# Mean of squares in two TensorE products, and a final norm of gain first, root second, stored in three pieces

## The chip, the cores and the metric

The kernel runs on one core of a Trainium2 chip. The metric is the device time of one launch in microseconds, as the median of several runs. The core has TensorE (PE) for matrix products, VectorE (DVE), ScalarE (ACT) and GpSimd (POOL) for elementwise work, SyncE (SP) for issuing transfers, and 16 DMA engines that move data between HBM and the on-chip SBUF. Products land in the eight banks of PSUM.

## The reference, cut to what matters

Two blocks of two layers each run one after the other over 256 tokens of width 1024; a second stream of 256 tokens goes along in the first block, and 16 meta tokens stand ahead of the 256 in the second. Between all the mixing and feed-forward parts stands a root-mean-square norm:

```python
def rms_norm(x, gain=None):                       # first block, and the same as rmsnorm in the second
    xf = x.astype(jnp.float32)
    y = xf * lax.rsqrt(jnp.mean(xf * xf, axis=-1, keepdims=True) + EPS)
...
x = x + 0.5 * mx[2] * swiglu(modulate(rms_norm(x), mx[0], mx[1]), w1, w3, w2)      # ffn1
x = x + mx[5] * (mix_x @ w_out)                                                    # out1
x = x + 0.5 * mx[8] * swiglu(modulate(rms_norm(x), mx[6], mx[7]), w1, w3, w2)      # ffn2
...
h = h + mix @ w_out                               # out2, second block
h = h + (silu(hn @ w_gate) * (hn @ w_up)) @ w_down    # ffn, second block
...
h = rmsnorm(h, final_norm)                        # after the last layer
return h[:, N_META:]
```

So ten times a residual sum `x` is finished and the mean of its squares is needed, for each token over its 1024 values; the last time is the final norm, whose result is the output.

## The kernel before

**Layout.** Activations lie transposed: the 1024 features are 8 chunks (`KC = 8`) of 128 partitions, and the tokens are columns. `resid` holds the running sum, 8 chunks by 16 + 512 columns. Weights come as a stream of 512 KB units, 8 blocks of 128x128 each, which SP loads into a ring of six; ACT rounds each unit to its high part (`ring_high`, L1382) and DVE subtracts to get the low part (`ring_low`, L1884). Every linear product is three PE products (L810 to L812): high weight by high input, high weight by low input, low weight by high input, all in the reduced format fp32r. Where `wide_units` holds, high and low inputs stand side by side and two products do (L817, L818).

**The mean.** When a product for chunk `d` of a residual sum is ready in a bank, DVE adds it into `resid` (`add` in `residual`, L2076 and L2078), ACT squares the chunk (`square`, L1403) and DVE adds the square into `sumsq` (`sum_squares`, L1925). Chunk 0 is squared straight into `sumsq`, the others into the two halves of `squares` by turns (`d % 2`). After chunk 7, PE multiplies `sumsq` by a 128x128 matrix of 1/1024 (`mean_square`, L824). This one product sums over the partitions and hands every partition the mean. It is in full fp32; the trace shows it as two instructions of PE. ACT makes the inverse root by Ln and Exp (`root_of_mean`, L1389 and L1392).

**The order around it.** Each engine has its own hand-written order and waits on semaphores; nothing is scheduled by a planner. The steps that use the mean are of three kinds:

- Four boundaries are done in two column groups of 256 (streams x and z): behind `ffn1` of layers 0 and 1, behind `out1` of layer 0 and behind `ffn2` of layer 0. The last two or three chunks (`late`) are produced group by group. PE takes the mean of group 0 five products into group 1 (L1007), and the mean of group 1 inside the next stage, after chunk 2 of its first units (L891). DVE then runs `norm`: for each chunk, x times scale times root (L1950), from which ACT (L1430) and DVE (L1959) or POOL (L632) make the high and low parts that PE multiplies next. The DVE order is written in `residual`, from L2108 on: the additions of group 1 stand between the norms of group 0.
- Five boundaries have one group, and the root is applied late: the next stage multiplies unnormed values, and DVE scales its results. PE takes the mean after chunk 3 of the next stage's first units (L895).
- The last one, behind `ffn` of layer 1, ends the kernel: there is no more work for PE. DVE makes the output chunk by chunk (L2626), each time `resid` times gain times root, into `xf` (`x_place` in the trace); SP stores chunks 0 to 3 when four are done and chunks 4 to 7 when all are (L605), 512 KB each.

That is 14 calls of `mean_square`: eight in the first kind, five in the second, one in the last.

## Time and profile before

| what | us |
|---|---|
| median of three runs | 2393.43 |
| the three runs | 2393.42, 2393.43, 2395.51 |
| the profiled execution | 2393.11 |
| its span in the trace | 2390.9 |
| outside the span | 2.2 |
| PE busy | 2357.6 (99% of the span) |
| DVE busy | 1538.4 (64%) |
| ACT busy | 1011.5 (42%) |

The busy time of PE overlaps itself, since matmuls are pipelined: how long one takes from the stream is the distance from its start to the start of the next, not its length. Starts are therefore the thing to read in the rows of PE. A row with "x2" is two instructions in a row. Times within the trace count from the start of the span.

### The profile page before, as it was taken

The page shows a single profiled execution, that of the slowest core. Times are in us where ns is not written, and L with a number is a line of the kernel's source. Part 1 is how long each engine was busy: PE and PEld are TensorE (multiplying, and loading weights), DVE is VectorE, ACT ScalarE, POOL GpSimd, SP SyncE. Part 2 cuts the span into 40 slices and gives each one's busy share as a digit, 9 for nine tenths or more (in the row PEclk, how much of TensorE's full clock was granted, in tenths as well). Part 3 has the DMA queues.
Part 4 walks back from the last instruction along what each step waited for, and adds up shares of the span by engine and source line. Part 5 has one row for each costly group of instructions (what it writes and reads, how often), then busy time and mean ns, then how long its engine had stood idle before and what let it go on. Part 6 is the DMA issues. An engine that isn't in the chain of part 4 may idle for free.

```text
span 2390.9 us, 36502 instructions
## 1 busy us (share of the span) xinstructions
PE 2357.6 (99%) x14394; PEld 2043.4 (85%) x14394; DVE 1538.4 (64%) x2617; ACT 1011.5 (42%) x1690; POOL 407.9 (17%) x425
## 2 busy tenths in 40 slices
PE   9999999999999999999999999999999999999998
PEld 6888888777888888888888877999889999999887
DVE  5888765874698865523323586666677665667874
ACT  5222234645522223422223455545455444446653
POOL 2221211240222221111011131121000220000110
PEclk9999999999999999999999999999999999999999
DMA  9566542112367664222233222555434555434553
GB/s 352 194 211 210 177 158 91 63 54 92 117 219 236 239 220 159 89 97 97 97 97 97 91 71 81 185 182 189 161 115 134 176 175 173 149 119 155 186 193 132
DMA packets 97864, 360.75 MB, mean 151 GB/s; under 512 B 11024, under 2 KB 11792, under 8 KB 96544
## 3 DMA queue, kind: packets, MB, share of 16 engines
q1 hardware_dynamic: 75744, 272.84, 34.0%
q0 software_dynamic: 21952, 85.59, 10.1%
q8 instruction: 115, 1.88, 0.3%
q14 instruction: 53, 0.43, 0.1%
HBM read 357.34 MB, written 1.05 MB: 150 GB/s over the span
## 4 chain that ended last, share of the span: by engine, by line
PE 92%; DVE 3%; ACT 2%; issue 1%; DMA 1%; POOL 0%; DVEq 0%; ACTq 0%; POOLq 0%
PE bank L810 25%; PE bank L812 25%; PE bank L811 25%; PE bank L817 6%; PE bank L818 3%; PE bank L1162 1%; PE bank L1132 1%; PE bank L1150 1%; PE bank L1184 1%; DVE ring_low L1884 1%; ACT ring_high L1382 1%; DMA arena<-w_mod_first_dram 1%; PE bank L1111 0%; PE bank L1072 0%; PE bank L1331 0%
## 5 line engine op out<-in xcount | busy, mean ns | idle before, releaser
L1884 DVE TENSOR_TENSOR ring_low<-ring,ring_high 128x1024 fp32r<-128x1024 f32 x520 | 640.2, 1232 | 483.3 <-ACT ring_high L1382 481.4
L810 PE MATMUL bank<-x_parts,ring_high 128*128 128x512 f32 (+2 forms) x2308 | 800.3, 347 | 4.3 <-POOL x_parts L632 2.2
L1382 ACT ACTIVATE ring_high<-ring 128x1024 fp32r<-128x1024 f32 x520 | 547.7, 1054 | 586.9 <-PE bank L812 543.9
L812 PE MATMUL bank<-x_parts,ring_low 128*128 128x512 f32 (+2 forms) x2308 | 786.9, 341 | 0.0
L811 PE MATMUL bank<-x_parts,ring_high 128*128 128x512 f32 (+2 forms) x2308 | 785.6, 340 | 0.0
L810 PEld LDWEIGHTS bank<-x_parts,ring_high 128*128 128x128 f32 x2308 | 435.3, 189 | 70.8 <-issue 14.4
L812 PEld LDWEIGHTS bank<-x_parts,ring_low 128*128 128x128 f32 x2308 | 435.4, 189 | 47.4
L811 PEld LDWEIGHTS bank<-x_parts,ring_high 128*128 128x128 f32 x2308 | 435.8, 189 | 46.9 <-issue 1.0
L642 POOL TENSOR_TENSOR hidden_parts<-fresh,hidden_parts 128x512 fp32r<-128x512 f32 (+2 forms) x132 | 204.9, 1552 | 1006.4 <-ACT hidden_parts L1516 1006.4
L1897 DVE CUSTOM_DVE_ANT_0 mod_products<-mod_ring,csilu 128x1024 bf16<-128x1024 f32 x224 | 302.0, 1384 | 35.3 <-DMA mod_ring<-w_mod_dram 34.1
L810 PE MATMUL bank<-hidden_parts,ring_high 128*128 128x512 f32 (+2 forms) x814 | 280.9, 345 | 0.5 <-POOL hidden_parts L642 0.5
L812 PE MATMUL bank<-hidden_parts,ring_low 128*128 128x512 f32 (+2 forms) x814 | 280.1, 344 | 0.0
L811 PE MATMUL bank<-hidden_parts,ring_high 128*128 128x512 f32 (+2 forms) x814 | 280.1, 344 | 0.0
L810 PEld LDWEIGHTS bank<-hidden_parts,ring_high 128*128 128x128 f32 x814 | 153.6, 189 | 19.1 <-POOL hidden_parts L642 0.9
L811 PEld LDWEIGHTS bank<-hidden_parts,ring_high 128*128 128x128 f32 x814 | 153.6, 189 | 18.2
L812 PEld LDWEIGHTS bank<-hidden_parts,ring_low 128*128 128x128 f32 x814 | 153.5, 189 | 18.0
L1505 ACT ACTIVATE act_out<-bank 128x512 f32<-128x512 f32 x66 | 39.5, 599 | 264.0 <-PE bank L812 264.0
L817 PE MATMUL bank<-x_parts,ring_high 128*128 128x512 f32 x352 | 123.2, 393 | 0.0
L817 PE MATMUL bank<-hidden_parts,ring_high 128*128 128x512 f32 x308 | 106.9, 392 | 0.0
L810 PE MATMUL bank<-early_parts,ring_high 128*128 128x258 f32 x352 | 99.9, 284 | 0.0
L812 PE MATMUL bank<-early_parts,ring_low 128*128 128x258 f32 x352 | 99.3, 282 | 0.0
L811 PE MATMUL bank<-early_parts,ring_high 128*128 128x258 f32 x352 | 99.3, 282 | 0.0
(267 smaller groups left out, 2760.0 us busy)
## 6 DMA issues: line engine op xcount, KB each, us to landing
ring<-stream_dram SPq DMA_DIRECT2D x517, 512.0 KB, 3.4
mod_ring<-w_mod_dram POOLq DMA_DIRECT2D x128, 512.0 KB, 4.5
arena<-w_mod_first_dram POOLq DMA_DIRECT2D x8, 1024.0 KB, 11.9
ring<-stream_dram POOLq DMA_DIRECT2D x3, 512.0 KB, 10.8
arena<-na_bias_dram POOLq DMA_DIRECT2D x2, 768.0 KB, 11.9
mod_ring<-consts_dram POOLq DMA_DIRECT2D x1, 1076.0 KB, 5.4
resid<-x_dram POOLq DMA_DIRECT2D x2, 512.0 KB, 6.0
resid<-ctx_dram POOLq DMA_DIRECT2D x2, 512.0 KB, 7.2
```

Of the source, the lines that this page charges most:

```text
L642: pool.tensor_tensor(lo[:, f], fresh[:, f % 2, 0:n], hi[:, f].bitcast(F32), ALU.subtract).then_inc(*made("hidden_low", tag, h, f))
L810: pe.matmul(out, w[0][:, b], xh, start=start, stop=False)
L811: pe.matmul(out, w[0][:, b], xl, start=False, stop=False)
L812: return pe.matmul(out, w[1][:, b], xh, start=False, stop=stop)
L817: pe.matmul(bank.rearrange("p (k n) -> p k n", k=2), w[0][:, b], both, start=start, stop=False)
L818: return pe.matmul(bank[:, 0:NX], w[1][:, b], high, start=False, stop=stop)
L1132: mm = pe.matmul(out, pr["q"][r, q:q + nq], pr["k"][r, 0:NZ if twin else nk], start=not fox, stop=True, skip_group_check=nq < P)
L1150: mm = pe.transpose(p[0:rows, kt * P:kt * P + nq], probs[0:nq, b, e, kt * P:kt * P + rows], cst(C_IDENT, nq, nq))
L1382: act.activation(high[:, i % SPLIT], ring[:, u % LOADED], ACT.Copy).then_inc(high_parts, 1)
L1505: act.activation(act_out[:, f % 2, 0:n], p[:, 0:n], ACT.Silu).then_inc(*made("silu", tag, h, f, frees=("gate", tag, h, f)))
L1884: dve.tensor_tensor(low[:, u % LOADED], ring[:, u % LOADED], high_f[:, i % SPLIT], ALU.subtract).then_inc(low_parts, 1)
L1897: dve.tensor_tensor_reduce(junk[:, s], mod_ring[:, n % MOD_RING], csilu[:, s], 1.0, 0.0, ALU.mult, ALU.add, mod[:, l, s, j:j + 1]).then_in ...
```

## The change

Three edits:

1. `mean_square` makes two accumulating products into the same bank. The first multiplies `sumsq` with chunks 0 to 6 in it; the second multiplies the square of chunk 7 straight from `squares`. DVE's addition of the square of chunk 7 is gone, at all 14 places.
2. In the last stage (`ffn`, layer 1) ACT writes `resid` times gain into `xf` after it has squared each chunk. DVE then multiplies `xf` by the root in place, in three instructions over 4, 3 and 1 chunks, in place of eight instructions of one chunk.
3. SP stores each of the three pieces (512, 384 and 128 KB) when it is ready, in place of two halves.

```diff
+STORES = [(0, 4), (4, 7), (7, 8)]
...
-            for g in range(2):
-                sp.wait_ge(*when("final_norm", (g + 1) * KC // 2 - 1))
-                cols = slice(g * KC * NX // 2, (g + 1) * KC * NX // 2)
-                sp.dma_start(A["out"][:, cols], xf[:, cols]).then_inc(*made("out_stored", g, by=16))
-            sp.wait_ge(*when("out_stored", 1))
+            for i, (c0, c1) in enumerate(STORES):
+                sp.wait_ge(*when("final_norm", i))
+                cols = slice(c0 * NX, c1 * NX)
+                sp.dma_start(A["out"][:, cols], xf[:, cols]).then_inc(*made("out_stored", i, by=16))
+            sp.wait_ge(*when("out_stored", len(STORES) - 1))
...
             def mean_square(tag, g):
                 a, b = norm_cols(tag, g)
-                pe.wait_ge(*when("sumsq", *sum_key(tag, KC - 1, g)))
-                pe.matmul(take("mean", tag, g)[:, 0:b - a], cst(C_ONESD), sumsq[:, a:b], start=True,
-                          stop=True).then_inc(*made("mean", tag, g))
+                p = take("mean", tag, g)[:, 0:b - a]
+                pe.wait_ge(*when("sumsq", *sum_key(tag, KC - 2, g)))
+                pe.matmul(p, cst(C_ONESD), sumsq[:, a:b], start=True, stop=False)
+                pe.wait_ge(*when("resid_squares", *sum_key(tag, KC - 1, g)))
+                pe.matmul(p, cst(C_ONESD), squares[:, (KC - 1) % 2, a:b], start=False, stop=True).then_inc(
+                    *made("mean", tag, g))
...
+                            if tag == ("ffn", 1):
+                                act.activation(xf[:, d * NX:(d + 1) * NX], resid[:, d, META:META + NX], ACT.Identity,
+                                               scale=small[:, S_FINAL + d:S_FINAL + d + 1]).then_inc(
+                                                   *made("final_gained", d))
...
-                    sum_squares(tag, KC - 1, "all")
...
-                sum_squares(tag, KC - 1, 0)
...
-                sum_squares(tag, KC - 1, 1)
...
             dve.wait_ge(*when("rstd", (("ffn", 1), 0)))
-            for c in range(KC):
-                dve.scalar_tensor_tensor(xf[:, c * NX:(c + 1) * NX], resid[:, c, META:META + NX],
-                                         small[:, S_FINAL + c:S_FINAL + c + 1], rstd[:, 0, 0:NX],
-                                         ALU.mult, ALU.mult).then_inc(*made("final_norm", c))
+            for i, (c0, c1) in enumerate(STORES):
+                dve.wait_ge(*when("final_gained", c1 - 1))
+                x = xf[:, c0 * NX:c1 * NX].rearrange("p (c n) -> p c n", n=NX)
+                dve.tensor_tensor(x, x, rstd[:, 0:1, 0:NX].broadcast_to([P, c1 - c0, NX]), ALU.mult).then_inc(
+                    *made("final_norm", i))
```

PE at the mean of group 1 behind `out1` of layer 0, in the middle of the first units of `ffn2`. Before:

```order
L812 MATMUL bank<-x_parts,ring_low 128x256
L824 MATMUL bank<-sumsq,const 128x256
L810 MATMUL bank<-x_parts,ring_high 128x256
L811 MATMUL bank<-x_parts,ring_high 128x256
L812 MATMUL bank<-x_parts,ring_low 128x256
```

and now, with the lines numbered one or two higher:

```order
L813 MATMUL bank<-x_parts,ring_low 128x256
L826 MATMUL bank<-sumsq,const 128x256
L828 MATMUL bank<-squares,const 128x256
L811 MATMUL bank<-x_parts,ring_high 128x256
L812 MATMUL bank<-x_parts,ring_high 128x256
```

One product more stands between the weight products; the same holds at the 13 other places, of which three have 272 columns and the rest 256.

DVE at the same boundary, before (the additions into `sumsq` are L1925, the norms L1950 and L1959):

```order
L1959 SCALAR_TENSOR_TENSOR x_parts<-arena,mod,x_parts 128x256
L2078 SCALAR_TENSOR_TENSOR resid<-bank,mod,resid 128x256
L1925 TENSOR_TENSOR sumsq<-sumsq,squares 128x256 x2
L1950 SCALAR_TENSOR_TENSOR arena<-resid,mod,rstd 128x256 x2
L1959 SCALAR_TENSOR_TENSOR x_parts<-arena,mod,x_parts 128x256
```

and now:

```order
L1964 SCALAR_TENSOR_TENSOR x_parts<-arena,mod,x_parts 128x256
L2083 SCALAR_TENSOR_TENSOR resid<-bank,mod,resid 128x256
L1933 TENSOR_TENSOR sumsq<-sumsq,squares 128x256
L1955 SCALAR_TENSOR_TENSOR arena<-resid,mod,rstd 128x256 x2
L1964 SCALAR_TENSOR_TENSOR x_parts<-arena,mod,x_parts 128x256
```

One addition is gone from between the last residual sum and the norm of chunk 4 of group 0.

DVE at the end of the program, before:

```order
L2067 SCALAR_TENSOR_TENSOR resid<-bank,resid 128x256
L2070 SCALAR_TENSOR_TENSOR resid<-bank,resid 128x256
L1925 TENSOR_TENSOR sumsq<-sumsq,squares 128x256
L2076 TENSOR_TENSOR resid<-resid,bank 128x256
L1925 TENSOR_TENSOR sumsq<-sumsq,squares 128x256 x2
L2626 SCALAR_TENSOR_TENSOR x_place<-resid,small,rstd 128x256 x8
```

and now:

```order
L2072 SCALAR_TENSOR_TENSOR resid<-bank,resid 128x256
L2075 SCALAR_TENSOR_TENSOR resid<-bank,resid 128x256
L1933 TENSOR_TENSOR sumsq<-sumsq,squares 128x256
L2081 TENSOR_TENSOR resid<-resid,bank 128x256
L1933 TENSOR_TENSOR sumsq<-sumsq,squares 128x256
L2630 TENSOR_TENSOR x_place<-x_place,rstd 128x1024
L2630 TENSOR_TENSOR x_place<-x_place,rstd 128x768
L2630 TENSOR_TENSOR x_place<-x_place,rstd 128x256
```

The last addition into `sumsq` is gone, and three instructions stand for eight. On ACT, an Identity with the gain now follows each of the eight squares of this stage, the last one between the square of chunk 7 and Ln.

## Rows read from the trace of the kernel before

**Rows 1.** The page: busy time of PE, DVE and ACT, and the chain that ended last.
```profile
PE 2357.6 (99%) x14394; PEld 2043.4 (85%) x14394; DVE 1538.4 (64%) x2617; ACT 1011.5 (42%) x1690; POOL 407.9 (17%) x425
...
PE 92%; DVE 3%; ACT 2%; issue 1%; DMA 1%; POOL 0%; DVEq 0%; ACTq 0%; POOLq 0%
```
**Rows 2.** Timeline of PE behind ffn1: start, us, engine, line, operation.
```profile
387.11 0.59 PE L824 MATMUL bank<-sumsq,const 128*128 128x256 f32 x2
387.35 0.47 PE L810 MATMUL bank<-hidden_parts,ring_high 128*128 128x256 f32 x1
387.66 0.28 PE L811 MATMUL bank<-hidden_parts,ring_high 128*128 128x256 f32 x1
387.77 0.28 PE L812 MATMUL bank<-hidden_parts,ring_low 128*128 128x256 f32 x1
```
**Rows 3.** Timeline of PE: full fp32 products one behind the other, in a mixing stage.
```profile
569.31 1.88 PE L1111 MATMUL bank<-squares,const 128*128 128x512 f32 x4
571.03 1.89 PE L1105 MATMUL bank<-dft,x_place 128*128 128x256 f32 x8
572.85 0.44 PE L1162 MATMUL bank<-arena 128*64 128x256 f32 x2
```
**Rows 4.** Stretch, us, then busy PE, PEld, DVE, ACT, POOL; clock, DMA share, GB/s.
```profile
600.00:640.00 40.00, 38.00 (x296) 36.23 (x295) 23.70 (x44) 22.85 (x44) 8.35 (x9) 1.00 0.22 70
970.00:1003.00 33.00, 31.81 (x253) 30.68 (x253) 20.60 (x40) 18.97 (x39) 7.85 (x8) 1.00 0.15 54
386.00:411.00 25.00, 25.00 (x235) 23.54 (x234) 16.88 (x33) 16.03 (x34) 7.69 (x8) 1.00 0.25 85
```
**Rows 5.** What PE waited for, 600 to 640 us: total, times, longest.
```profile
PE bank L810 <- POOL x_parts L632: 1.1, 3, 0.4
PE bank L824 <- DVE sumsq L1925: 0.6, 1, 0.6
```
**Rows 6.** Timeline behind out1 of layer 0: the mean of group 0 and the root.
```profile
611.67 0.59 PE L824 MATMUL bank<-sumsq,const 128*128 128x256 f32 x2
...
612.30 0.47 ACT L1389 ACTIVATE rstd<-bank,eps_one 128x256 f32<-128x256 f32 x1 [1.29 <-PE bank L824]
```
**Rows 7.** Timeline of DVE and POOL at the same boundary, ten microseconds later.
```profile
620.98 0.42 DVE L1925 TENSOR_TENSOR sumsq<-sumsq,squares 128x256 f32<-128x256 f32 x1
621.55 0.72 DVE L1925 TENSOR_TENSOR sumsq<-sumsq,squares 128x256 f32<-128x256 f32 x1 [0.16 <-ACT squares L1403]
622.20 0.87 DVE L1950 SCALAR_TENSOR_TENSOR arena<-resid,mod,rstd 128x256 f32<-128x256 f32 x2
...
621.03 0.96 POOL L632 TENSOR_TENSOR x_parts<-arena,x_parts 128x256 fp32r<-128x256 f32 x1 [2.10 <-ACT arena L1433]
```
**Rows 8.** The chain that ended last, from the square of chunk 7 on: start, us, what.
```profile
2381.92 0.42 ACT squares L1403
...
2382.37 0.44 DVE sumsq L1925
...
2382.85 0.71 PE bank L824 x2
...
2383.59 0.48 ACT rstd L1389
```
**Rows 9.** Timeline of DVE and SP at the end of the program.
```profile
2381.81 0.99 DVE L1925 TENSOR_TENSOR sumsq<-sumsq,squares 128x256 f32<-128x256 f32 x2
2384.55 3.26 DVE L2626 SCALAR_TENSOR_TENSOR x_place<-resid,small,rstd 128x256 f32<-128x256 f32 x8 [1.75 <-ACT rstd L1392]
...
2386.24 1.93 SPq L605 DMA_DIRECT2D out_dram<-x_place  x2
```
**Rows 10.** DMA, 2386 to 2391 us in 40 slices; then the issues there.
```profile
DMA  0000000057999979997008999999799500000000
...
out_dram<-x_place SPq DMA_DIRECT2D x2, 512.0 KB, 2.6
```
**Rows 11.** A group of DVE by shape: busy us, mean ns, idle before.
```profile
L1884 DVE TENSOR_TENSOR ring_low<-ring,ring_high 128x1024 fp32r<-128x1024 f32 x520 | 640.2, 1232 | 483.3 <-ACT ring_high L1382 481.4
```

More of the change, by code:

```diff
@@ L1926, in sum_squares @@
                     *made("sumsq", tag, d, g))
-                if g == "all" and d == KC - 1:
-                    for k in range(2):
-                        ev.table[("sumsq", tag, d, k)] = ev.table[("sumsq", tag, d, g)]
             def low_part(tag, out, c, n, whole):
```

## The prediction

> **What bounds the kernel now.** I read the page first: PE is busy 99% of the span and carries 92% of the chain that ended last, DVE is busy 64% and ACT 42% [rows 1]. Whatever is added to PE's stream therefore costs its full length, unless PE would have waited right behind it. Whatever leaves DVE is worth something only where PE, or the end of the kernel, waits for DVE. So each of the 14 calls has to be placed: where is PE full, and where does it wait. Second, the timeline of PE around a mean, for the price of one product [rows 2, 3]. Third, the busy time by stretch and the waits of PE at the grouped boundaries [rows 4, 5], with the timelines of the engines that it waits for [rows 6, 7]. Last, the chain and the transfers at the end, where PE has nothing more to do and each saved step counts [rows 8 to 10].
>
> **The price of one mean product.** In the stream behind ffn1 the product (L824, two instructions) starts at 387.11, the next product (L810) at 387.35 and the one after (L811) at 387.66; two weight products of this width are 0.11 to 0.12 apart (387.66 to 387.77) [rows 2]. So from 387.11 to 387.66 are 0.55 us, of which 0.12 are L810's own: one mean product takes 0.43 us of PE. Part of this could be the change from full fp32 to fp32r and back, which a second product beside the first wouldn't pay again. Full fp32 products that follow each other show that it isn't: two of 512 columns (L1111, x4) take 569.31 to 571.03, 0.86 each, which is 0.43 for 256 columns; four of 256 columns (L1105, x8) take 571.03 to 572.85, 0.455 each with the change at their end [rows 3]. I take 0.43 for 256 columns, and 0.43 x 272 / 256 = 0.46 for the three of 272. What it could cost less: 0.24, the distance from L824 to L810 alone [rows 2]. What it could cost more: if the second product had to wait until the first has left the array before it adds to the same bank, the remainder of a product's 0.59 over its 0.24 [rows 2], 0.35, comes on top: 0.78. L1105 adds in pairs into one bank and doesn't show this [rows 3].
>
> **Eight calls in four grouped boundaries.** The stretch behind ffn1 of layer 0 shows PE busy 25.00 of 25.00 us [rows 4], and so does that of layer 1: no wait to hide in. Two products each: 4 x 0.43 = +1.72. That the mean and so the root comes 0.43 later costs nothing more, since PE itself is later by as much.
>
> Behind out1 and ffn2 of layer 0 PE waits: busy 38.00 of 40 and 31.81 of 33 us [rows 4]; in the first the waits are for low parts that POOL makes (L632) and for `sumsq` itself [rows 5]. These follow DVE's norm, so DVE's sequence sets the pace there, and there the edit counts twice. First it loses: the mean of group 0 starts at 611.67 without a wait, and ACT sits idle 1.29 us until it is there, at 612.30 [rows 6]. With two products Ln starts 0.43 later, and the whole chain of norms with it. Then it gains: between the addition for chunk 6 (620.98) and the norm of chunk 4 (622.20) stands the addition for chunk 7. Without it the norm can start 0.33 after 620.98 (its 0.42 less the overlap by which DVE's rows follow each other), in place of 1.22: 0.89 earlier. But that addition took 0.72 where its neighbour took 0.42, with POOL's L632 (621.03 to 621.99) beside it [rows 7]. This slowdown of 0.30 comes from the neighbour, not from the operation, and I expect the norm that moves up into its place to take it over. So the gain is 0.89 - 0.30 = 0.59, and the chain ends 0.43 - 0.59 = -0.16 against before. PE catches up with it in its later waits: after its two longer means it is up to 0.86 late, and the waits here are 2.0 and 1.2 us. Two such boundaries: -0.32. Bounds: if the norm doesn't take over the slowdown, 2 x (0.43 - 0.89) = -0.92; if nothing of the waits gives way, 4 x 0.43 = +1.72.
>
> **Five calls in single-group boundaries.** The mean stands in the middle of PE's stream, the root is needed only when a bank is scaled much later, and PE waits for neither. 2 x 0.43 + 3 x 0.46 = +2.24. DVE's five additions less are worth nothing, DVE being ahead there.
>
> **The end.** Step by step against the chain [rows 8]. The mean: DVE's two additions run from 2381.81 to 2382.80, the second 2382.37 on [rows 8, 9], so the first, 0.42 long, ends at 2382.23; with 0.04 of issue the first product starts at 2382.27. The square of chunk 7 is ready at 2382.34, ahead of the second product. The two take 0.71 + 0.43 = 1.14, to 2383.41, in place of 2382.85 + 0.71 = 2383.56: only 0.15 gained, since the product takes the time that the addition took. ACT's new Identity stands behind the square; if it takes the square's 0.42 [rows 8] it ends at 2382.76, ahead of Ln at 2383.44: hidden behind PE.
> The norm: DVE's eight instructions run 3.26 from 2384.55 to 2387.81, one each 0.40. A product of 1024 columns takes 1.23 (L1884, the same form in other tiles) [rows 11]; with 0.42 for 256 columns [rows 7] that is 0.15 + 1.05 per 1000 columns, so 0.96 for 768. With overlaps of 0.08 the three end at 1.23 + 0.88 + 0.34 = 2.45: 0.8 less.
> The stores: the first issue was at 2386.24, 1.69 behind the start of DVE [rows 9]; now it comes at 1.25. In the slices of 0.125 us, data flows from slice 8 (2387.0) to 18, stops for two, and flows from 21 (2388.6) to 31 (2390.0): about 1.35 us of data each, a gap of 0.2, the first data 0.85 behind the issue, and 0.9 from the last data to the end of the span [rows 10]. The next issues come 0.88 and 1.2 behind the first, faster than data flows, so the queue never runs dry: data begins at 2384.40 + 1.25 + 0.85 = 2386.50 and ends 2.7 later, at 2389.2, in place of 2390.0. The end gains 0.8: 0.15 from the mean, 0.45 from the earlier issue, 0.2 from the gap. Bounds: 0, if the shorter rows of the third store cost what the gap gives and the first comes no earlier; 1.5, if the mean gained the whole addition (0.48) and the last piece of 128 KB landed with less behind it.
> The one wait that is added on SP, for the third piece, has nothing behind it but the end.
> The Trainium skill speaks against the third store: "DMA: Bandwidth & Descriptors", "Anatomy of one DMA — SWDGE (gpsimd) path", puts a fixed 2.0 us on every DMA, and its "Rules for kernel authors" say to coalesce. The two stores here each took 2.6 us to land, but the data of the second began 0.2 behind that of the first [rows 10], so this part runs side by side; by the page's sum taken in series the end would be 2 us later, by the rows it is hidden.
>
> **The sum.** 1.72 - 0.32 + 2.24 - 0.8 = +2.8 us. On the profiled execution's 2393.11 that is 2395.9; the median is 0.3 above that execution, so 2396.3, which is 0.12% slower. The ACT work added (eight Identities) lies in ACT's idle time (42% busy); were that cover gone, each would delay the high part of a weight unit by some 0.4, eight of them 3.4 in all. A measurement of this kernel can tell some 0.2% (4.8 us) from no change.
>
> **The rivals.**
> *A: the second product drains the first.* The mechanism on the slow side, at `mean_square`: a product costs 0.78, not 0.43. Against it: L1105. PE: 9 products at full boundaries and singles x 0.78 = 7.0 and a little for columns, two chains at +0.78 - 0.59, the end -0.8 + 0.35: +7.0 in all, 2400.4. It decides (over +4.8) from about 0.6 a product.
> *B: the chain doesn't give way.* Each of the four calls at out1 and ffn2 costs its 0.43: +4.8, 2398.3. For it: POOL paces some of the waits. Against: POOL waits for the norm.
> *C: almost free.* The product shares weights and bank with its neighbour and costs 0.24, and the norm doesn't inherit POOL's slowdown: 9 x 0.24 + 2 x (0.24 - 0.89) - 0.8 = +0.1, 2393.5. Rows 3 speak against it.
> *D: the end gives nothing*, because the stores are bound otherwise: +3.6, 2397.1.
> *E: stores in series.* The mechanism in this kernel: the third data begins only when the second has landed, 0.9 + 0.85 behind its data: +2.8 + 1.7 = +4.5, 2397.9. The gap of 0.2 between the two stores of before speaks against it [rows 10]. The fixed cost of the Trainium skill's page, "DMA: Bandwidth & Descriptors", taken in series, would be this case.
> *F: DVE shortened pays wherever a norm is made*, and the end gains 1.5: +2.8 - 0.6 - 0.7 = +1.5, 2394.9.
>
> **How the numbers follow.** Forecast 50%, F 12%, D 10%, B 9%, C 7%, A 5%, E 3%, and 4% for what I don't see, on either side. The forecast's own range is 2395.0 to 2397.6. The range of 8 in 10 takes in F, D and part of B: 2394.0 to 2398.4. Faster by over 0.2% needs -4.8, which no case reaches: 0.02. Slower by over 0.2% is A, a half of B, a third of E and the unseen: 0.12. The same: 0.86.
>
> **What would show it.** In the trace after: 56 instructions of mean products in place of 28, and about 1.7 us of PE in place of 0.9 at each boundary's two calls. PE behind ffn1 later by 0.86 than before; behind out1 and ffn2 no later than it came in. No wait of PE for `sumsq` or `squares` over 0.2. At the end from the last linear product to Ln 2.0 where it was 2.15, three DVE rows of 1.23, 0.96 and 0.42, data without a gap. A PE distance from the first to the second product over 0.5 would mean A; a gap ahead of the third store's data E; PE later by 0.8 behind out1 B.

## The result, and the profile after

The changed kernel takes 2398.11 us (median of 15 runs, 2396.00 to 2400.01) against 2393.42 us for the kernel before in the same session (15 runs, 2391.55 to 2395.51): ratio 1.0021, 95% interval 1.0015 to 1.0028, that is 4.7 us slower. The forecast was 2396.3 us, +2.8, and no difference that a measurement can tell. The time lies inside the stated range (2394.0 to 2398.4), near its upper end; the kernel is slower by 1.7 times the forecast, and measurably so. The execution that was profiled took 2398.5 us (span 2396.3), against 2393.11 (span 2390.9) before.

In the kernel after, the weight products stand at L811 to L813 (before L810 to L812), the wide ones at L818 and L819 (L817 and L818), the mean at L826 and L828, the norm at L1955, the addition of squares at L1933, DVE's last products at L2630, the stores at L606.

The page of the kernel after: busy time of each engine, and the chain that ended last. They answer to [rows 1].

```profile
PE 2363.7 (99%) x14422; PEld 2048.6 (85%) x14422; DVE 1533.9 (64%) x2598; ACT 1014.7 (42%) x1698; POOL 409.0 (17%) x425
...
PE 92%; DVE 3%; ACT 2%; issue 1%; DMA 1%; POOL 0%; DVEq 0%; ACTq 0%; POOLq 0%
```

PE has 28 more instructions and is busy 6.1 us longer, 0.7 more than the whole difference of the two spans (5.4). DVE is busy 4.5 us less, which bought nothing by itself.

PE's timeline behind ffn1 of layer 0, kernel after (start, us, engine, line, operation). It answers to [rows 2].

```profile
387.19 0.59 PE L826 MATMUL bank<-sumsq,const 128*128 128x256 f32 x2
387.62 0.59 PE L828 MATMUL bank<-squares,const 128*128 128x256 f32 x2
387.87 0.47 PE L811 MATMUL bank<-hidden_parts,ring_high 128*128 128x256 f32 x1
388.17 0.28 PE L812 MATMUL bank<-hidden_parts,ring_high 128*128 128x256 f32 x1
```

The second product starts 0.43 behind the first, and the product behind them follows after 0.25, as it did before. The price of a mean product is 0.43 us, as forecast.

To see where the rest went, the same product of PE was looked up in both traces, one after another, and the difference of the two start times was followed through the program. It steps up at the boundaries, and at three more places:

| place | forecast, us | trace after minus trace before, us |
|---|---|---|
| ffn1 of layer 0 and 1 | +1.72 | +0.86 and +0.86 |
| out1 and ffn2 of layer 0 | -0.32 | +0.01 and +0.02 |
| five single-group boundaries | +2.24 | +2.29 |
| 1640 to 1700 us, no boundary | 0 | +1.0 |
| 751 us, a wait for POOL | 0 | +0.40 |
| 2073 us, a wait for DVE | 0 | +0.3 |
| the end | -0.8 | -0.55 |

The boundaries make 4.04 where 3.64 was forecast; the rest of the 5.4 are steps of 0.1 to 0.2 of either sign. What was not in the sum at all, and is larger than any other difference, is the fourth row. Two products, 232 products apart, of the kernel before and then of the kernel after:

```profile
1648.14 0.28 PE L818 MATMUL bank<-hidden_parts,ring_low 128*128 128x256 f32 x1
...
1688.36 0.28 PE L818 MATMUL bank<-hidden_parts,ring_low 128*128 128x256 f32 x1
```
```profile
1650.98 0.28 PE L819 MATMUL bank<-hidden_parts,ring_low 128*128 128x256 f32 x1
...
1691.97 0.28 PE L819 MATMUL bank<-hidden_parts,ring_low 128*128 128x256 f32 x1
```

By the start times, which the trace holds to the nanosecond, the same 232 products take 40.21 us before and 40.98 after. PE waits for nothing there and the granted clock is 1.00 in both, as the stretch from 1645 to 1700 us shows, before and after (PE busy, clock, DMA share, GB/s; of the products that read `hidden_parts`):

```profile
1645.00:1700.00 55.00, 55.00 (x335) 1.00 0.54 181
```
```profile
1645.00:1700.00 55.00, 55.00 (x320) 1.00 0.55 180
```

Products of 512 and 256 columns take turns there. From the start of a 512-column product to the next start are 231.5 ns on the mean before and 236.7 after. After, the distances repeat every six instructions: 236, 113, 233, 117, 241, 120 ns, 1060 in all. Before, they stay within 230 to 233 and 112 to 118 ns, and six instructions take 1040 on the mean. The stretch holds 154 such pairs of products, each 6.6 ns longer, about 1.0 us.

DVE and POOL at out1 of layer 0, kernel after. It answers to [rows 7].

```profile
622.27 0.41 DVE L1933 TENSOR_TENSOR sumsq<-sumsq,squares 128x256 f32<-128x256 f32 x1
622.31 0.95 POOL L633 TENSOR_TENSOR x_parts<-arena,x_parts 128x256 fp32r<-128x256 f32 x1 [2.10 <-ACT arena L1437]
622.60 1.35 DVE L1955 SCALAR_TENSOR_TENSOR arena<-resid,mod,rstd 128x256 f32<-128x256 f32 x2
```

The norm starts 0.33 behind the addition for chunk 6, as forecast (1.22 before), but its two instructions take 1.35 where they took 0.87: the first of them takes 0.95 in place of 0.47, beside POOL's L633. The norm inherits 0.48 of slowdown from its neighbour, not 0.30. What PE waits for, 600 to 642 us (it answers to [rows 5]):

```profile
PE bank L811 <- POOL x_parts L633: 1.1, 3, 0.4
PE bank L811 <- DVE x_parts L1964: 0.2, 1, 0.2
```

The wait of 0.6 for `sumsq` is gone and the three waits for POOL are what they were, since POOL's parts are as late as PE is.

The end of the kernel after: PE's last linear product, the additions, the mean, the root, DVE's products and the stores; then 2391.5 to 2396.5 us of DMA in 40 slices, and the issues. They answer to [rows 8 to 10].

```profile
2387.11 0.28 PE L813 MATMUL bank<-hidden_parts,ring_low 128*128 128x256 f32 x1
...
2387.77 0.42 DVE L1933 TENSOR_TENSOR sumsq<-sumsq,squares 128x256 f32<-128x256 f32 x1
2387.88 0.42 ACT L1407 ACTIVATE squares<-resid 128x256 f32<-128x256 f32 x1 [6.62 <-DVE resid L2081]
2388.21 0.49 ACT L1539 ACTIVATE x_place<-resid,small 128x256 f32<-128x256 f32 x1
2388.33 0.67 PE L826 MATMUL bank<-sumsq,const 128*128 128x256 f32 x2 [0.94 <-DVE sumsq L1933]
2388.84 0.59 PE L828 MATMUL bank<-squares,const 128*128 128x256 f32 x2
2389.47 0.47 ACT L1393 ACTIVATE rstd<-bank,eps_one 128x256 f32<-128x256 f32 x1 [0.78 <-PE bank L828]
...
2390.43 2.43 DVE L2630 TENSOR_TENSOR x_place<-x_place,rstd 128x1024 f32<-128x1024 f32 x3 [2.24 <-ACT rstd L1396]
2391.68 1.71 SPq L606 DMA_DIRECT2D out_dram<-x_place  x3
```
```profile
DMA  0000000098979998997999999988970000000000
...
out_dram<-x_place SPq DMA_DIRECT2D x1, 512.0 KB, 2.7
out_dram<-x_place SPq DMA_DIRECT2D x1, 384.0 KB, 2.9
out_dram<-x_place SPq DMA_DIRECT2D x1, 128.0 KB, 2.9
```

The Identity is hidden, the first issue comes 1.25 behind the start of DVE's products and the data flow without a gap, all as forecast. Two things are not. Ln starts 2.36 behind the last linear product, 0.08 earlier than before (2.44), where the forecast had 0.15; its "2.0 where it was 2.15" doesn't count from this product. And from the first issue to the end of the span it is 4.58 us, hardly less than before (4.61), though the gap is gone.

### The profile page after: what moved, and what is told of

Same layout as the page of the kernel before. It is cut to its first block, busy times and chain, and to the rows that moved or that the text cites. A ratio compares the mean times of both kernels' runs of the same rounds, so it can differ in the third digit from the quotient of the medians.

```text
span 2396.3 us, 36535 instructions
## 1 busy us (share of the span) xinstructions
PE 2363.7 (99%) x14422; PEld 2048.6 (85%) x14422; DVE 1533.9 (64%) x2598; ACT 1014.7 (42%) x1698; POOL 409.0 (17%) x425
## 4 chain that ended last, share of the span: by engine, by line
PE 92%; DVE 3%; ACT 2%; issue 1%; DMA 1%; POOL 0%; DVEq 0%; ACTq 0%; POOLq 0%
PE bank L811 25%; PE bank L813 25%; PE bank L812 25%; PE bank L818 6%; PE bank L819 3%; PE bank L1166 1%; PE bank L1136 1%; PE bank L1154 1%; PE bank L1188 1%; DVE ring_low L1892 1%; ACT ring_high L1386 1%; DMA arena<-w_mod_first_dram 1%; PE bank L1115 0%; PE bank L1076 0%; PE bank L1335 0%
## 5 line engine op out<-in xcount | busy, mean ns | idle before, releaser
L811 PE MATMUL bank<-x_parts,ring_high 128*128 128x512 f32 (+2 forms) x2308 | 800.1, 347 | 3.9 <-POOL x_parts L633 1.8
L813 PE MATMUL bank<-x_parts,ring_low 128*128 128x512 f32 (+2 forms) x2308 | 786.7, 341 | 0.0
L812 PE MATMUL bank<-x_parts,ring_high 128*128 128x512 f32 (+2 forms) x2308 | 785.4, 340 | 0.0
L811 PEld LDWEIGHTS bank<-x_parts,ring_high 128*128 128x128 f32 x2308 | 435.3, 189 | 70.0 <-issue 14.3
L812 PEld LDWEIGHTS bank<-x_parts,ring_high 128*128 128x128 f32 x2308 | 435.7, 189 | 46.9 <-issue 1.0
L813 PEld LDWEIGHTS bank<-x_parts,ring_low 128*128 128x128 f32 x2308 | 435.1, 189 | 47.4
L811 PE MATMUL bank<-hidden_parts,ring_high 128*128 128x512 f32 (+2 forms) x814 | 280.9, 345 | 0.8 <-POOL hidden_parts L643 0.8
L813 PE MATMUL bank<-hidden_parts,ring_low 128*128 128x512 f32 (+2 forms) x814 | 280.1, 344 | 0.0
L812 PE MATMUL bank<-hidden_parts,ring_high 128*128 128x512 f32 (+2 forms) x814 | 280.1, 344 | 0.0
L811 PEld LDWEIGHTS bank<-hidden_parts,ring_high 128*128 128x128 f32 x814 | 153.6, 189 | 19.5 <-POOL hidden_parts L643 1.2
L812 PEld LDWEIGHTS bank<-hidden_parts,ring_high 128*128 128x128 f32 x814 | 153.6, 189 | 18.2
L813 PEld LDWEIGHTS bank<-hidden_parts,ring_low 128*128 128x128 f32 x814 | 153.5, 189 | 18.0
L818 PE MATMUL bank<-x_parts,ring_high 128*128 128x512 f32 x352 | 123.2, 393 | 0.0
L818 PE MATMUL bank<-hidden_parts,ring_high 128*128 128x512 f32 x308 | 107.9, 395 | 0.0
L811 PE MATMUL bank<-early_parts,ring_high 128*128 128x258 f32 x352 | 99.9, 284 | 0.0
L813 PE MATMUL bank<-early_parts,ring_low 128*128 128x258 f32 x352 | 99.3, 282 | 0.0
L812 PE MATMUL bank<-early_parts,ring_high 128*128 128x258 f32 x352 | 99.3, 282 | 0.0
```

Source lines behind the costliest of these rows:

```text
L811: pe.matmul(out, w[0][:, b], xh, start=start, stop=False)
L812: pe.matmul(out, w[0][:, b], xl, start=False, stop=False)
L813: return pe.matmul(out, w[1][:, b], xh, start=False, stop=stop)
L818: pe.matmul(bank.rearrange("p (k n) -> p k n", k=2), w[0][:, b], both, start=start, stop=False)
```

## The experiments

Two traces can't tell what is the edit and what differs between any two executions, so the edits were taken apart and each part timed beside the kernel before on the same chip. A pair is the two accumulating products of the changed `mean_square`. Kernels that have pairs at some calls only rest on this switch, shown as it stands in the kernel before (e2, e6, e7, e9); e4, e8, e10, e12 and e16 have the same switch in the changed kernel:

```
-                pe.wait_ge(*when("sumsq", *sum_key(tag, KC - 1, g)))
-                pe.matmul(take("mean", tag, g)[:, 0:b - a], cst(C_ONESD), sumsq[:, a:b], start=True, stop=True) ...
+                if not paired(tag, g):
+                    (the two lines above)
+                    return
+                (the two waits and two products of the changed kernel)
...
+                if d == KC - 1 and paired(tag, 0 if g == "all" else g):
+                    return     # sum_squares: no addition for chunk 7
```

**How far two executions differ (e1).** No edit.

> The kernel before, unchanged, timed beside itself. In the two traces the boundaries add 4.0 us and the tail gives 0.5, and some 1.9 us of the profiled difference (0.4 at 751, 0.9 between 1640 and 1690, 0.3 at 2073) has no part of the edit at its place. Theory N (those 1.9 us are drift between executions): this run's trace differs from the first trace of the kernel before by up to about 1 us at such places, in either direction, at the same median within 0.1%. Theory S (the shifted stream makes them): this trace lies on the first one within 0.2 us everywhere.

Measured: 2393.17 us against 2393.52, ratio 0.9997 (0.9988 to 1.0006). Against the first trace of the same kernel, its trace steps 0.2 us down at 751, 1.5 down between 1406 and 1410, and 0.5 up at 2073; between 1640 and 1700 the two have the same shift throughout. Theory N holds for 751 and 2073, and not for the 1.0 us between 1640 and 1700. The largest step is the clock. The stretch of 5 us at 1405, PE busy, granted clock, DMA share, GB/s, first of the kernel before, then of e1:

```profile
1405.00:1410.00 5.00, 4.90 (x39) 0.66 0.01 3
```
```profile
1405.00:1410.00 5.00, 5.00 (x48) 1.00 0.08 13
```

Behind a mixing stage, in which PE waits for DVE twice (2.0 and 0.5 us, the same in both traces), PE runs at 1.2 GHz for some 3.4 us in the one (0.66 granted over 5 us) and at 2.4 in the other: 256-column products stand 213 ns apart in place of 120. That is worth 1.5 us. In the times the mean granted clock shows it too: of the 31 runs of the kernel before beside e5 to e8, the 7 with 0.999 took 2391.35 to 2392.58 us, the 23 with 0.998 a median of 2393.96, the one with 0.997 2395.44.

**Pairs everywhere, end as before (e2), and the end alone (e3, e4).** Edits: e2 `paired` returns True; e3 the Identities, three products and three stores of the change, no pairs; e4 is e3 with

```
+        def paired(tag, g):
+            return tag == ("ffn", 1)
```

> Only the paired mean products, at all 14 calls; end of the kernel as before (eight products of DVE, two stores). Theory P (each call costs what the trace shows at its boundary): the boundaries +4.0, the last call -0.1, so +3.9 us. Theory S (the later stream loses another 1 to 2 us away from the boundaries): +5 to +6. The forecast on record had +3.6 less 0.15, so +3.5.

> Only the end of the kernel is changed: eight Identities on ACT, three products on DVE, three stores; every mean product single, as before. Theory P: -0.45, from the first issue that comes 0.45 earlier, and nothing from the stores, whose last landing in the changed kernel's trace is 4.20 behind the first issue in place of 4.22. The forecast on record had -0.65 (0.45 and a gap of 0.2). Rival: eight Identities of 0.4 to 0.5 us in ACT's stream at the last boundary delay the squares or high parts, and the end gains nothing.

> The pair at the last call alone, with the changed end; the other 13 calls single. Theory P: -0.08 for the mean and -0.45 for the issue, so -0.5 us, and 0.1 from e3. The forecast on record had -0.8. If the pair at the end were worth the whole addition that it removes, 0.48 less than e3.

Measured: e2 2398.66 (1.0020, 1.0011 to 1.0029), +5.1; e3 2392.95 (0.9997, 0.9989 to 1.0006), -0.6; e4 2392.78 (0.9994, 0.9985 to 1.0003), -0.7, all against 2393.52. The end's gain is too small for eleven runs to prove, but the traces place it: from Ln to the first issue 2.21 us in e3, e4 and after, 2.66 before; from the last linear product to Ln 2.44 in e3 as before, 2.36 in e4 and after. So -0.45 and -0.08. The whole loss is in the pairs: e2's steps at the boundaries repeat those of the changed kernel to 0.05 us, and the stretch from 1640 to 1700 has 236.7 ns again, where e1, e3 and e4 have 231.5 to 231.8.

**Is it the number of instructions ahead? (e5)** The wait for the first data is filled with idle products; nine of them are cut in two (`halved` is 7 and 2 in the first two calls).

```
+                for _ in range(2 * halved):
+                    pe.matmul(psum[IDLE_BANK][:, 0:NX // 2], zeros[:, 0:P], zeros[:, 0:NX // 2], start=True, stop=True)
+                for _ in range(count - halved):
```

> The kernel before, in which nine of the 256-column idle products at the start (they only keep PE busy while the first data loads) are issued as two of 128 columns each: the same columns of work, and nine more products in PE's stream ahead of everything. Nine is the number of mean products that the pairs add ahead of 1640 us. Between 1640 and 1700 us the 512-column products follow each other every 231.5 to 231.8 ns in the kernel before and in the three other single-mean traces, and every 236.7 ns in both traces with pairs. Theory A (the spacing there depends on where the instructions stand in the stream): 236.7 here too, and about +0.9 us in that stretch and in the median. Rival C (the pairs themselves, their waits, or the shifted neighbours on DVE and ACT make it): 231.5 to 231.8, and the median of before.

Measured: 2393.67 against 2393.67 (1.0001, 0.9992 to 1.0010), and the 232 products take 1648.89 to 1689.10, 40.21 us. Theory A falls. This kernel has no pair, yet PE's wait at 751 us is longer than in the changed kernel. POOL's timeline and PE's waits from 700 to 780 us, first in e5, then in e1:

```profile
740.91 2.24 POOL L642 TENSOR_TENSOR hidden_parts<-fresh,hidden_parts 128x512 fp32r<-128x512 f32 x1 [7.55 <-ACT hidden_parts L1518]
```
```profile
PE bank L810 <- POOL hidden_parts L642: 1.0, 1, 1.0
```
```profile
740.71 1.29 POOL L642 TENSOR_TENSOR hidden_parts<-fresh,hidden_parts 128x512 fp32r<-128x512 f32 x1 [7.66 <-ACT hidden_parts L1516]
```
```profile
PE bank L810 <- POOL hidden_parts L642: 0.3, 1, 0.3
```

POOL's subtraction at 741 us takes 1.3 to 2.3 us from one trace to the next (1.72 and 1.29 in the two of the kernel before); behind it stands the DMA issue for DVE's next modulation piece, and DVE, ACT, POOL and PE follow. The changed kernel had 2.10 and a wait of 0.8, the kernel before 1.72 and 0.5, and e6 and e7, with pairs, waited only 0.2. The step comes with and without pairs, in both directions, so it is taken as drift and not as part of the edit.

**Which calls cost (e6, e7).**

```
e6: return tag[0] == "ffn1" or len(groups_of(tag)) == 1 and tag != ("ffn", 1)
e7: return tag in (("out1", 0), ("ffn2", 0))
```

> Pairs at the two ffn1 boundaries (four calls) and at the five single-group boundaries only; the end as before. Theory P: 4 x 0.43 and 2.29, so +4.0 us, and up to 0.9 more if the spacing of products between 1640 and 1700 is disturbed here too. Theory that the additions removed from DVE pay elsewhere: less than +3.5.

> Pairs at out1 and ffn2 of layer 0 only (both groups, four calls); the end as before. Theory P, from the trace after: +0.43 and -0.40 at each, so 0.0 at the boundaries, and +0.3 if POOL's low part at 751 us is late again as in both traces with pairs: 0 to +0.3. The forecast on record had -0.3. The rival in which the chain doesn't give way: +1.7.

Measured: e6 2399.22 (1.0024, 1.0014 to 1.0034), +5.5; e7 2394.30 (1.0002, 0.9993 to 1.0011), +0.6, both against 2393.67. In e7's trace PE is 0.43 later behind the first pair of out1 and comes out of the boundary 0.02 later than it went in. One step of e7's trace stands where this kernel has no pair: +0.98 at ffn1 of layer 1, where ACT waited 2.8 us for a weight transfer (1.6 before) and PE 0.4 for `sumsq`; no other trace without a pair there has it. All the loss comes from the nine calls where PE is full. e6 has the 236.7 ns, e7 not. Five calls ahead of 1640 us are pairs in e6, e2 and the changed kernel and in no kernel with the faster spacing so far: four at ffn1, and the one behind out1 of layer 1 at 1516 us. The last is the nearest, and between it and 1700 us PE doesn't wait.

**The call behind out1 of layer 1 (e9, e10, e11, e13, e14).** Edits: e9 `paired` is `tag == ("out1", 1)`; e10 the changed kernel with `paired` as `tag != ("out1", 1)`; the other three have no pair, and at this one call

```
e11: the single mean product issued twice, same operands
e13: issued three times
e14: +  pe.matmul(p[:, 0:2], cst(C_ONESD), sumsq[:, a:a + 2], start=True, stop=True)   ahead of it
```

> One pair only, at the single-group boundary behind out1 of layer 1 (1516 us); all else as before. It is the one call that every trace with 236.7 ns between 1640 and 1700 has as a pair, and every trace with 231.5 to 231.8 as a single product. Theory D (what stands in PE's stream there sets the rhythm in which the products behind it follow each other, up to the next wait): 236.7 ns, so +0.46 for the product and +0.9 for the stretch, +1.4 us. Rival A2 (the number of added instructions ahead, in some other count than e5's): 231.5 to 231.8, since e7 with four more and the kernel before with none show that; +0.5 us.

> The changed kernel with the mean behind out1 of layer 1 as a single product again; 13 pairs and the changed end. Theory D: 231.5 to 231.8 ns between 1640 and 1700, and 1.4 us less than the changed kernel: 4.04 - 0.46 - 0.5, so +3.1 us against before. Rival A2: 236.7 ns stays, +4.0.

> The kernel before with the mean product behind out1 of layer 1 issued twice in a row, with the same operands and no second wait; DVE keeps its addition. If the product itself shifts the rhythm (theory D, the plain form): +0.46 at 1516 and 236.7 ns between 1640 and 1700. If the pair's second wait, or DVE without its addition, does: +0.46 and 231.5 to 231.8 ns.

> The mean product behind out1 of layer 1 issued three times with the same operands, everything else as before. Theory D1 (any added product there brings the slower spacing): 236 ns between 1640 and 1700, +0.9 at 1516 and +0.9 in the stretch. Theory D2 (the spacing follows from the moment, to some nanoseconds, at which the stream starts to run without waits, so another length of the delay can give the faster one back): 231.5 to 231.8 possible; one of the two runs of this call then shows it. The sum at 1516: +0.9 in both.

> Ahead of the single mean product behind out1 of layer 1 stands one more product of 2 columns instead of 256, all else as before. It costs some 0.2 us (the 2-column products at the start stand about 0.15 apart for each of their two instructions). Theory D1: 236 ns between 1640 and 1700. Theory D2: 236 or 231.5, by the length of the delay. If only a full mean product brings the slower spacing, 231.5 to 231.8.

Measured, with the time of the same 232 products; the third column is how much later PE runs behind the call than ahead of it, against the trace of before:

| kernel | what stands at the call | added at 1516, us | 232 products, us | time against before |
|---|---|---|---|---|
| e1, e5, e10 | one product | 0 | 40.21 | 0.9997, 1.0001, 1.0013 |
| e9 | pair | 0.46 | 40.98 | 1.0009 (1.0000 to 1.0018) |
| after | pair | 0.45 | 40.98 | 1.0021 (1.0015 to 1.0028) |
| e11 | same product twice | 0.46 | 40.98 | one run, 2394.94 us |
| e13 | same product three times | 0.86 | 40.21 | one run, 2394.54 us |
| e14 | 2 columns, then one product | 0.23 | 40.21 | one run, 2394.15 us |

The other traces agree: 40.98 in e2, e6 and e15, which have a pair there, 40.21 in before, e3, e4, e7, e8, e12 and e16, which have one product.

e9 is +1.8 us (2395.28 against 2393.51) for one call, where its product costs 0.46. e10, with 13 pairs, is +2.8 us (1.0005 to 1.0022), 1.9 less than the changed kernel had in its own session; 1.4 was expected. Some of both may be the clock of 1406 us: a mean granted clock of 0.999 came in none of e9's 11 runs, in 7 of e10's 11 and in 6 of the 27 of the kernel before. e11 shows that the second wait and DVE's missing addition have no part in it. e13 and e14 decide between D1 and D2: a longer delay and a shorter one both give the fast pattern back, and e14 adds two instructions just as e11 does. So it isn't that work or instructions were added but by how much the stream was moved. In PE's timeline the first block is e11, the slow pattern, the second e13, the third e14, both fast with more work than before:

```profile
1648.86 0.28 PE L818 MATMUL bank<-hidden_parts,ring_low 128*128 128x256 f32 x1
...
1689.85 0.28 PE L818 MATMUL bank<-hidden_parts,ring_low 128*128 128x256 f32 x1
```
```profile
1649.34 0.28 PE L818 MATMUL bank<-hidden_parts,ring_low 128*128 128x256 f32 x1
...
1689.55 0.28 PE L818 MATMUL bank<-hidden_parts,ring_low 128*128 128x256 f32 x1
```
```profile
1648.83 0.28 PE L818 MATMUL bank<-hidden_parts,ring_low 128*128 128x256 f32 x1
...
1689.04 0.28 PE L818 MATMUL bank<-hidden_parts,ring_low 128*128 128x256 f32 x1
```

**Taken out of the changed kernel itself (e17).**

```
                 pe.wait_ge(*when("sumsq", *sum_key(tag, KC - 2, g)))
+                if tag == ("out1", 1):
+                    pe.matmul(p, cst(C_ONESD), sumsq[:, a:b], start=True, stop=True)
                 pe.matmul(p, cst(C_ONESD), sumsq[:, a:b], start=True, stop=False)
```

> The changed kernel with a third, superfluous mean product at the one call behind out1 of layer 1. Theory D2, with e13 (three products there had 231.9 ns): the spacing between 1640 and 1700 falls from 236.7 back to 231.5 to 232, -0.9, for +0.43 at the call: 0.5 us faster than the changed kernel in the trace, with more work; +4.2 us against the kernel before. If the pair sets the slower spacing whatever stands beside it: 236.7, and 0.4 slower than the changed kernel.

Measured: 2397.15 against 2393.59, ratio 1.0017 (1.0008 to 1.0026), +3.6 us where the changed kernel has +4.7. The 232 products take 40.21 us again:

```profile
1650.76 0.28 PE L819 MATMUL bank<-hidden_parts,ring_low 128*128 128x256 f32 x1
...
1690.97 0.28 PE L819 MATMUL bank<-hidden_parts,ring_low 128*128 128x256 f32 x1
```

The trace shows the expected removal, for 0.43 us of work that nobody needs. That the whole kernel comes out 1.1 us nearer to the kernel before than the changed one did fits, but the two intervals overlap; the rows are the proof, not the medians.

**The third store (e15).** The changed kernel with

```
-STORES = [(0, 4), (4, 7), (7, 8)]
+STORES = [(0, 4), (4, 8)]
```

> The changed kernel with two products of 1024 columns and two stores of 512 KB instead of three. In the changed kernel's trace the data of the three stores flow from 0.85 behind the first issue without a gap to 3.63 behind it, and SP goes on 0.57 later, 4.20 in all. Theory P (the third store gave back what it took): the second issue 1.15 behind the first, before the first store's data has ended (2.1), so also without a gap, and SP 4.1 to 4.2 behind the first issue. If the third store pays, 4.3 to 4.4.

The same DMA stretch in e15, 2391.5 to 2396.5 us; its span ends at 2396.0 and its first issue is at 2391.65:

```profile
DMA  0000000099997999799999999899400000000000
...
out_dram<-x_place SPq DMA_DIRECT2D x2, 512.0 KB, 2.8
```

The data begin in slice 8 in both and end in slice 28 with two stores, in slice 29 with three. From the first issue to the end of the span it is 4.33 us, against 4.58 with three stores and 4.61 before; e16, with two stores, has 4.33 again, and the other traces with three have 4.58 to 4.60. The last store lands 3.93 behind the first issue, against 4.19 with three, earlier than either expectation. The gap of the kernel before was worth 0.3 and closes with two stores too, since the second issue comes 1.14 behind the first. The third store took 0.25 of it back. By the start and end times of the packets the data take 2.79 us in all with three stores and 2.73 with two, so 0.06 of the 0.25 are data; the other 0.19 pass between the last data and the end. The one run took 2398.94 us, within the range of the changed kernel's runs: the time alone shows no gain.

**The parts that gain, without those that cost (e8, e12, e16).** e16 is e8 with the two stores of e15.

```
+            return tag == ("ffn", 1) or g == 1 and tag in (("out1", 0), ("ffn2", 0))
```

> Pairs only at group 1 of out1 and ffn2 of layer 0 and at the last call, with the changed end. Theory P: at out1 and ffn2 the norm of chunk 4 starts 0.89 earlier and inherits 0.40, and no 0.43 stands at the head of the chain: -0.45 each; the end -0.5: -1.4 us in all, 2392.0, just under what five rounds tell apart. If the chain of norms isn't what PE waits for, -0.5.

> The kernel of e8 once more, to narrow its interval: pairs at group 1 of out1 and ffn2 of layer 0 and at the last call, with the changed end. From its first trace: -0.5 and -0.6 at the two boundaries and -0.5 at the end, -1.6 us (0.9993); by its first timing -2.2. If that was luck: -0.5 or nothing.

> The kernel of e8 and e12 (pairs at group 1 of out1 and ffn2 of layer 0 and at the last call, products and stores of the changed end) with two stores of 512 KB in place of three. In e15's trace the end comes 0.25 us earlier behind Ln than with three. Expected: e8's and e12's -2.2 and -1.2, mean -1.7, and 0.25 more, so about -2.0 us (0.9992), with 231.5 to 231.8 ns between 1640 and 1700.

Measured: e8 2391.43 against 2393.67 (0.9992, 0.9983 to 1.0001), e12 2392.32 against 2393.51 (0.9996, 0.9987 to 1.0005), e16 2392.18 against 2393.59 (0.9994, 0.9985 to 1.0002). In e8's trace PE comes out of the two boundaries 0.39 and 0.37 us earlier than it went in. The steps of the trace make 0.76 there and 0.55 at the end, so -1.3 with three stores and -1.6 with two. All three medians are below the kernel before, by 2.2, 1.2 and 1.4, but every single interval includes 1, and the unchanged kernel of e1 came out 0.35 lower as well. That e8 shows more than the rows have is in part luck with the clock: 5 of its 11 runs had a mean granted clock of 0.999, against 7 of 31 of the kernel before. A gain of about 1.3 us is what the rows say; the timings agree with it and don't prove it.

## Why the prediction was wrong

**Right: the price of a product.** 0.43 for 256 columns, 0.43 and 0.45 at the two single-group boundaries of that width, 0.47 to 0.48 at the three with 272 columns, and four products at ffn1 in +1.72. Rivals A (draining, 0.78) and C (0.24) fall with the 0.43 between L826 and L828. e6 shows that DVE's removed additions pay nothing where PE is full.

**Wrong in size: the relief at out1 and ffn2.** The forecast had 0.43 - 0.89 + 0.30 = -0.16 each. The 0.43 and the 0.89 stand in the trace as forecast; the inherited slowdown measured 0.48, from 0.87 to 1.35 for the norm's first two instructions. What is inherited isn't a fixed amount but an end. In all 19 traces, each of the 209 additions and norms of 256 columns that DVE starts while one of POOL's low parts runs ends 0.28 to 0.29 us behind the end of that low part: before, 622.27 against 621.99 [rows 7]; after, 623.55 against 623.26. The norm that moves up starts earlier and still can't end earlier than that, so it is slowed by more than the addition was. So +0.02 each and 0.35 more in the sum. Rival B, in which nothing gives way, is not what happened: e7 shows PE coming out 0.02 later than it went in, not 0.86.

**Half right: the end.** The earlier issue gave its 0.45. The mean gave 0.08 and not 0.15: from the first product to Ln are 1.14 us, as forecast, but this first product started 0.56 behind the start of the addition for chunk 6, not 0.46. It came 0.14 behind the end of the addition that it waits for, where the forecast had 0.04. With the end as before the single product also starts 0.14 behind its addition in e6, e7, e9, e11, e13 and e14, and 0.05 behind in before, e1, e3 and e5; which of the two comes, no run explains. The stores gave 0.03 and not 0.2: the gap closed, and the third store took back 0.25 (e15). Rival E, a store's fixed time in series, fell: the slices have no gap. The Trainium skill gives a fixed 2.0 us per DMA ("DMA: Bandwidth & Descriptors", "Anatomy of one DMA — SWDGE (gpsimd) path"), fitted on DMAs that GpSimd issues; these stores are issued by SP, and whatever fixed time they have did not add up in series. The Trainium skill's advice to coalesce many small transfers ("Rules for kernel authors") was right here in direction, at 0.25 us in place of 2. Together the end gave 0.55 of 0.8.

**The step that failed: the sum had no term between the boundaries.** "Whatever is added to PE's stream therefore costs its full length" was taken to mean no more than its length. Behind the mean of out1 of layer 1 PE runs without a wait up to 1700 us, and where the added 0.46 moved it, the wide products of the last 60 us settle into a pattern of 1060 ns for six instructions in place of 1040: 1.0 us more. e9 and e11 bring it with one added product, e10 takes it away, and e13, e14 and e17 don't have it at another length of delay. None of the rivals had this mechanism. So the largest miss, 1.0 us, was put at nothing without a reason; the relief at out1 and ffn2 (0.35) and the end (0.25) were mis-sized beside it. The time fell inside the range by luck: the range was made to take in F, D and part of B, and none of them came. The sum with what was measured is 1.72 + 0.03 + 2.29 + 1.0 - 0.55 = +4.5 us; the timing says +4.7 (3.6 to 6.7). The same terms without the end give +5.0 for e2 (measured +5.1) and for e6 (+5.5).

**What remains.** The two profiled executions differ by 5.4 us, 0.9 more than these terms. Of this 0.4 are the wait at 751 us, which moves without a pair too (+0.5 in e5, -0.2 in e1), and 0.3 are at 2073 us, where the first trace of before is ahead of all other traces, those without pairs included. What sets the pattern, something in PE's own sequence or PE's timing against the other engines and the transfers, is not settled: it isn't the count of instructions ahead (e5) or at the call (e14), the second wait or DVE's missing addition (e11), or the clock (1.00 throughout). The delays that were tried are 0, 0.2, 0.5 and 0.9 us, the second in a single trace.

## What to carry to other kernels

On a full engine an added instruction costs at least its place in the stream (0.43 us here), and what it relieves on another engine is worth something only where someone waits for that engine: apply such an edit call by call, to the few calls whose wait it shortens. A relief next to a slow neighbour is worth its length less what the next instruction inherits from that neighbour, which here followed from the neighbour's end and not from its length. And when steps of a tenth of a per cent are summed, follow the difference of the start times through the whole program and keep a control beside it: it finds both the cost that no step named and the drift that looks like one.

## What the runs showed of the hardware

The same products ran at two speeds for 60 us, 1040 or 1060 ns for six of them, with no wait and at the full clock, and in the 19 traces this goes with how long PE was held 120 us earlier: none (10 traces), 0.2 (e14) and 0.9 us (e13, e17) of delay had the fast one, 0.5 us the slow one (after, e2, e6, e9, e11, e15). The 232 products took 40.21 or 40.98 us in every one of them, on different chips.

Behind one mixing stage in which PE had waited 2.0 and some 0.5 us, the clock was granted at half for nothing in e1 and for 3.4 us in the first trace of the same kernel, which cost 1.5 us; in e9's trace it was some 6.8 us (granted 0.50 and 0.82 in two stretches of 5 us). One subtraction on POOL took between 1.29 and 2.29 us. Both are larger than most terms of this sum.

A VectorE instruction took 0.95 us beside one of POOL's where it took 0.47 alone; such pairs of 256 columns ended 0.28 to 0.29 us apart, POOL's first, in all 209 cases.

A third, smaller store whose data followed without a gap still ended the kernel 0.25 us later than two.
